# Sample attention on dilated caches: four sequences side by side instead of four steps

## The edit

- The four 32-row parts of the bank now stand for four sequences, and the rows inside a part hold two sequences of 4 steps and 2 heads. The first group's tile is streamed once per sequence for all its steps, with 8 query columns in one weight tile. Four windows are taken together in 9 quads (they took 12).
- The ring is refilled in fours: the four windows of a call are released by one count, and windows 8 to 11, values 6 to 9, windows 12 to 15 and values 10 to 13 follow one another in the ring.
- In TensorE's order, four key windows (it was one) now stand ahead of the last bit count, and the other four ahead of the ties. Projection 27 is cut at 3 and 7 of its 8 steps by the ties and by the mask (it was cut at 2, by the mask alone).
- The tables of steps and sequences, and the copies that lay out queries and probabilities, follow the new layout.

```diff
@@ -41,7 +41,7 @@
 
 
 QCZ0 = 14
-NWIN = 3 * NB * NQ
+NWIN = NB + 2 * NB * NQ
 QCZ = 32 * NWIN
 
 
...
@@ -97,7 +97,7 @@
 
 
 RING = ([("page", n) for n in range(KITEMS)] + [("window", n) for n in range(NB)] + [("value", n) for n in range(6)]
-        + [(kind, n + (NB if kind == "window" else 6)) for n in range(NB) for kind in ("window", "value")]
+        + [(kind, n + 4 * i + (NB if kind == "window" else 6)) for i in range(2) for kind in ("window", "value") for n in range(4)]
         + [("value", n) for n in range(6 + NB, NGRP)])
 PLACE = {_item: _at for _at, _item in enumerate(RING)}
 
...
@@ -106,10 +106,16 @@
 
     used, landed, total, n = [], [], [0] * NKV, 0
     for at, (kind, i) in enumerate(RING):
-        end = f"ks{i // 8}" if kind == "page" and i // 2 % 4 == 3 else {("window", NB - 1): "dk", ("window", 2 * NB - 1): "do",
-                                                                           ("value", NGRP - 1): "so"}.get((kind, i))
-        n += 0 if end else i % 2 if kind == "page" else 1
-        used.append((end, None) if end else ("kv_used", n + 1 - i % 2 if kind == "page" else n))
+        last = i % {"page": 2, "window": 4, "value": 1}[kind] == {"page": 1, "window": 3, "value": 0}[kind]
+        end = None
+        if kind == "page" and i // 2 % 4 == 3:
+            end = f"ks{i // 8}"
+        elif kind == "window" and i // 4 % 2 == 1:
+            end = "dk" if i < NB else "do"
+        elif (kind, i) == ("value", NGRP - 1):
+            end = "so"
+        n += 0 if end else last
+        used.append((end, None) if end else ("kv_used", n if last else n + 1))
         total[at % NKV] += 16 if kind == "window" else 64
         landed.append(total[at % NKV])
     return used, landed, total, n
...
@@ -365,6 +371,11 @@
         def half(h2):
             return slice(64 * h2, 64 * h2 + 64)
 
+        def window_blocks(tile, g, rows=slice(0, P)):
+            o = 32 * (NB + (g - 1) * NB * NQ)
+            return tile[rows, o:o + 32 * NB * NQ].rearrange("p (m n) -> p m n", n=32)
         def each(ap, m):
 
             return ap.unsqueeze(2).to_broadcast([ap.shape[0], ap.shape[1], m])
...
@@ -405,7 +416,7 @@
             s = at % NKV
             what, item = RING[at]
             if what == "window":
-                engine.dma_start(kv[:, s, 0:9 * P], a["dil"][layer, item]).then_inc(S[f"kv_in{s}"], 16)
+                engine.dma_start(kv[:, s, 0:9 * P], a["dil"][layer, item // NB * NB + SEQ_ORDER[item % NB]]).then_inc(S[f"kv_in{s}"], 16)
                 return
             rec, entry = (KREC, 4 * item) if what == "page" else (VREC, 4 * (KITEMS + item))
             pages = nc.values_load_multi_w_load_instructions(
...
@@ -578,12 +589,15 @@
                 for g in range(3):
                     for h2 in range(2):
                         q = ptile(QC + g, TP, T, half(h2)).rearrange("p (b q) -> p b q", q=NQ)
-                        place = qcz[half(h2), :].rearrange("p (g b q n) -> p g b q n", g=3, b=NB, n=32)[:, g, :, :, QCZ0 + h2]
+                        if g == 0:
+                            place = qcz[half(h2), 0:32 * NB].rearrange("p (b n) -> p b n", b=NB)[:, :, QCZ0 + h2:QCZ0 + 2 * NQ:2]
+                        else:
+                            place = window_blocks(qcz, g, half(h2)).rearrange("p (b q) n -> p b q n", q=NQ)[:, :, :, QCZ0 + h2]
                         pool.tensor_copy(place, q).then_inc(S["qcz_ready"], 1)
                 for g in range(3):
                     for h2 in range(2):
-                        q = ptile(QC + g, TP, T, half(h2)).rearrange("p (b q) -> p b q", q=NQ)
-                        pool.tensor_copy(qcbd[half(h2), g, :, h2:2 * NB:2], q.rearrange("p b q -> p q b")).then_inc(S["qcbd_ready"], 1)
+                        q = ptile(QC + g, TP, T, half(h2)).rearrange("p (c m) -> p c m", c=4)
+                        pool.tensor_copy(qcbd[half(h2), g, :].rearrange("p (c n) -> p c n", c=4)[:, :, h2:16:2], q).then_inc(S["qcbd_ready"], 1)
                 pool.wait_ge(S["qcz_ready"], nth(L, "qcz_ready", 6))
                 pool.wait_ge(S["qcbd_ready"], nth(L, "qcbd_ready", 6))
                 rope(12)
...
@@ -835,9 +849,14 @@
                     tokens("vc", tt, 256, 640)
                 for g in range(3):
                     act.wait_ge(filled("dp"), nth(L, "dp"))
-                    act.activation(pz.rearrange("p (g b q n) -> p g b q n", g=3, b=NB, n=32)[:, g, :, :, QCZ0:QCZ0 + 2],
-                                   bank_of("dp")[:, g * P:(g + 1) * P].rearrange("p (q n) -> p q n", n=32)[:, :, 0:2 * NB].rearrange(
-                                       "p q (b h) -> p b q h", h=2), ACT.Copy).then_inc(drained("dp") if g == 2 else chain.next(), 1)
+                    src = bank_of("dp")[:, g * P:(g + 1) * P].rearrange("p (c n) -> p c n", c=4)[:, :, 0:16]
+                    if g == 0:
+                        src = src.rearrange("p c (i n) -> p c i n", i=2)
+                        place = pz[:, 0:32 * NB].rearrange("p (c i n) -> p c i n", c=4, n=32)[:, :, :, QCZ0:QCZ0 + 2 * NQ]
+                    else:
+                        src = src.rearrange("p c (m h) -> p c m h", h=2)
+                        place = window_blocks(pz, g).rearrange("p (c m) n -> p c m n", c=4)[:, :, :, QCZ0:QCZ0 + 2]
+                    act.activation(place, src, ACT.Copy).then_inc(drained("dp") if g == 2 else chain.next(), 1)
                 act.wait_ge(filled("dpn"), nth(L, "dpn"))
                 act.activation(dsn, bank_of("dpn")[0:32, 0:384].rearrange("p (g n) -> p g n", g=3), ACT.Copy).then_inc(drained("dpn"), 1)
                 evac(29)
...
@@ -977,44 +996,40 @@
                                  ptile(QI + h // 2, qt * P, (qt + 1) * P, half(r % 2)), ptile(KI, 0, P * (qt + 1), half(r % 2)))
                     ins.then_inc(filled(f"pdots{qt}{r}"), 1)
 
-                def windows(item, out, columns, start, stop):
-                    b = item % NB
-                    at = PLACE["window", item]
-                    pe.wait_ge(S[f"kv_in{at % NKV}"], landed(L, at))
+                def windows(first, out, columns, start):
+                    i = first // 4 % 2
+                    places = [PLACE["window", first + c] for c in range(4)]
+                    for at in places:
+                        pe.wait_ge(S[f"kv_in{at % NKV}"], landed(L, at))
                     for g in range(3):
-                        for t in range(NQ):
-                            tile = 1 + (g - 1) * NQ + t if g else 0
-                            c = 32 * (g * NB * NQ + b * NQ + t) + QCZ0 - 2 * b
-                            ins = mm(out[32 * t:32 * t + 32, g * P:(g + 1) * P], columns[:, c:c + 32], kv[:, at % NKV, tile * P:(tile + 1) * P],
-                                     start=(start and b == 0 and g == 0), stop=(stop and b == NB - 1))
+                        for t in range(NQ if g else 1):
+                            for c, at in enumerate(places):
+                                b = 2 * c + i
+                                n = NB + ((g - 1) * NB + b) * NQ + t if g else b
+                                tile = 1 + (g - 1) * NQ + t if g else 0
+                                o = 32 * n + QCZ0 - 8 * i - 2 * t
+                                ins = mm(out[32 * c:32 * c + 32, g * P:(g + 1) * P], columns[:, o:o + 32], kv[:, at % NKV, tile * P:(tile + 1) * P],
+                                         start=(start and i == 0 and g == 0), stop=(i == 1))
                     return ins
 
-                def window_keys(b):
-                    if b == 0:
+                def window_keys(i):
+                    if i == 0:
                         pe.wait_ge(S["qcz_ready"], nth(L, "qcz_ready", 6))
                         pe.wait_ge(drained("dk"), before(L, "dk"))
-                    ins = windows(b, bank_of("dk"), qcz, True, True)
-                    if b < NB - 1:
-                        ins.then_inc(S["kv_used"], 1)
-                    else:
-                        ins.then_inc(filled("dk"), 1)
-                def window_values(b):
-                    if b == 0:
+                    windows(4 * i, bank_of("dk"), qcz, True).then_inc(filled("dk") if i else S["kv_used"], 1)
+                def window_values(i):
+                    if i == 0:
                         pe.wait_ge(drained("dp"), nth(L, "dp"))
                         pe.wait_ge(drained("dpn"), nth(L, "dpn"))
                         pe.wait_ge(drained("do"), before(L, "do"))
                         for g in range(3):
                             mm(bank_of("do")[:, g * P:(g + 1) * P], dsn[:, g, :], vtok[0:32, 2, 256 + g * P:256 + (g + 1) * P], start=(g == 0))
-                    ins = windows(NB + b, bank_of("do"), pz, False, False)
-                    if b < NB - 1:
-                        ins.then_inc(S["kv_used"], 1)
-                    else:
-                        ins.then_inc(filled("do"), 1)
```

(35 more changed lines are left out.)

## What the kernel has to compute

```python
DEC_BATCH, DEC_SEQ = 8, 4
DIL_PATTERNS = ((128, 1), (512, 4), (2048, 16))   # window, dilation; 2 heads each, HEAD_DIM 64

def dilated_mix(qs, ks, vs, q_indices):
    outs, lses = [], []
    for (win, dil), q, k, v, qidx in zip(DIL_PATTERNS, qs, ks, vs, q_indices):
        n_keys = win // dil + 1
        idx = qidx[:, None] - dil * jnp.arange(n_keys)[None, :]
        kg, vg = k[:, idx], v[:, idx]
        s = jnp.einsum('bqhd,bqnhd->bqhn', q, kg).astype(jnp.float32) * (HEAD_DIM ** -0.5)
        lse = jax.nn.logsumexp(s, axis=-1)
        p = jnp.exp(s - lse[..., None])
        outs.append(jnp.einsum('bqhn,bqnhd->bqhd', p, vg))
        lses.append(lse)
    alpha = jax.nn.softmax(jnp.stack(lses, axis=0), axis=0)
    return jnp.concatenate([o * a[..., None] for o, a in zip(outs, alpha)], axis=2)
```

## The kernel as it stood

| | before |
|---|---|
| time, median of 3 (lowest to highest) | 655.52 us (652.36 to 656.72) |
| span of the profiled execution | 654.0 us |
| TensorE busy | 609.3 us, 93% |
| TensorE weight loads busy | 426.8 us, 65% |
| VectorE / GpSimd / ScalarE busy | 54% / 41% / 27% |
| DMA packets moved | 198.38 MB, mean 303 GB/s |
| chain that ended last, by engine | PE 71%, DMA 14%, VectorE 5%, ScalarE 4% |

### Its profile

One profiled execution on the slowest core, in us unless ns is written; L12 is line 12 of the kernel. 1 busy time (PEld: TensorE's weight loads), 2 busy tenths in 40 slices (PEclk: granted clock), 3 DMA queues, 4 the chain that ended last, 5 costly groups with the idle time before them and its releaser, 6 DMA issues.

```text
span 654.0 us, 13776 instructions
## 1 busy us (share of the span) xinstructions
PE 609.3 (93%) x4870; PEld 426.8 (65%) x4870; DVE 353.3 (54%) x1058; ACT 175.6 (27%) x433; POOL 267.8 (41%) x460
## 2 busy tenths in 40 slices
PE   5999999999998978999999999899999898799993
PEld 3766555767775755667777665577677766466772
DVE  3774645766766626334257565566566844433403
ACT  3025332322214112351111352222322231126201
POOL 0507541655435675342000474146452667641000
PEclk9999999988997988999999999999889899889998
DMA  8879999999958799987967799999996978995061
GB/s 302 304 277 342 369 370 402 402 381 325 340 152 296 235 379 361 299 280 258 399 223 252 258 369 368 388 399 367 358 329 220 302 245 302 370 358 186 28 269 72
DMA packets 71606, 198.38 MB, mean 303 GB/s; under 512 B 11537, under 2 KB 40370, under 8 KB 67442
## 3 DMA queue, kind: packets, MB, share of 16 engines
q1 hardware_dynamic: 49682, 99.99, 44.0%
q0 software_dynamic: 21856, 97.50, 41.6%
HBM read 189.30 MB, written 52.00 MB: 369 GB/s over the span
## 4 chain that ended last, share of the span: by engine, by line
PE 71%; DMA 14%; DVE 5%; ACT 4%; SPq 3%; issue 2%; ACTq 0%; DVEq 0%; POOLq 0%; POOL 0%
PE bank L881 68%; DMA kv<-in_kk 8%; DMA kv<-in_vv 5%; PE bank L926 3%; SPq L415 2%; DVE st L2041 1%; ACT srow L822 1%; ACT shared L716 1%; DVE shared L1682 1%; ACT shared L733 1%; DVE st L1688 1%; DVE srow L2035 1%; DMA x<-in_x 1%; DVE xn L2117 0%; SPq L411 0%
## 5 line engine op out<-in xcount | busy, mean ns | idle before, releaser
L881 PE MATMUL bank<-xn,w 128*128 128x288 f32 x1120 | 299.9, 423 | 0.0
L881 PEld LDWEIGHTS bank<-xn,w 128*128 128x128 f32 x1120 | 212.0, 195 | 71.8 <-issue 15.2
L415 POOL DMA_DIRECT2D kv<-in_vv x160 | 86.3, 540 | 64.6 <-PE bank L881 35.3
L415 POOL DMA_DIRECT2D kv<-in_kk x128 | 69.0, 539 | 104.3 <-issue 54.7
L669 ACT ACTIVATE pt<-bank 128x288 f32<-128x288 f32 x48 | 19.7, 410 | 218.2 <-PE bank L881 218.2
L881 PE MATMUL bank<-pt,w 128*128 128x288 f32 x256 | 64.9, 407 | 0.0
L881 PEld LDWEIGHTS bank<-pt,w 128*128 128x128 f32 x256 | 48.3, 190 | 13.6 <-issue 0.8
L508 POOL DMA_DIRECT2D out_keep<-in_buf x48 | 25.3, 531 | 66.7 <-PE bank L881 66.7
L881 PE MATMUL bank<-kv,pt 128*32 128x256 f32 x512 | 39.4, 421 | 12.8 <-DMA kv<-in_vv 12.0
L1559 DVE TENSOR_SCALAR_CACHE_REDUCE hit<-sc,tb 128x516 bf16<-128x516 f32 x62 | 46.5, 750 | 2.2
L881 PE MATMUL bank<-kv,qz 128*32 128x256 f32 x512 | 34.3, 385 | 0.0
(11 more groups left out here) (246 smaller groups left out, 810.7 us busy)
## 6 DMA issues: line engine op xcount, KB each, us to landing
w<-in_w SPq DMA_DIRECT2D x86, 512.0 KB, 8.4
out_keep<-in_buf POOLq DMA_DIRECT2D x16, 2044.0 KB, 14.6
kv<-in_kk SPq DMA_DIRECT2D x128, 160.0 KB, 8.5
kv<-in_kk POOLq DMA_DIRECT2D x128, 160.0 KB, 5.8
kv<-in_vv POOLq DMA_DIRECT2D x160, 128.0 KB, 5.3
kv<-in_dil SPq DMA_DIRECT2D x24, 576.0 KB, 7.2
kv<-in_vv SPq DMA_DIRECT2D x96, 128.0 KB, 4.9
out_keep<-in_buf POOLq DMA_DIRECT2D x16, 508.0 KB, 7.6
```

The source lines that it names most:

```text
L415: engine.dma_start(kv[:, s, r * rec:(r + 1) * rec], a["kk" if what == "page" else "vv"][bass.ds(page + layer * N_POOL, 1)].rearrange("o p ...
L881: return pe.matmul(out, lhsT, rhs, start=start, stop=stop, skip_group_check=True, **k)
```

## Expected

TensorE was taken to bound only through the chain shared with VectorE (keys stage) and the DMA queues (values stage). 2 x 1.15 + 0.7 = 3 us slower, less about 1 us for earlier value requests, gave 657.5 us, range 651 to 662.

## On the chip

Run time went up by 0.63%.

| | before | after |
|---|---|---|
| time, median (lowest to highest) | 653.99 us (650.12 to 659.12) | 657.89 us (654.94 to 661.95) |
| span of the profiled execution | 654.0 us | 655.6 us |
| TensorE busy | 609.3 us | 604.3 us |
| matmuls | 4870 | 4678 |
| bytes moved | 198.38 MB | 198.35 MB |

The ratio is 1.0063, with a 95% interval of 1.0044 to 1.0082: TensorE's busy time fell by 5.0 us and the kernel is 0.6% slower.

A forecast was written before the change was run, and what follows sets the result against it.

The forecast's parts named there:

- The arithmetic saved: Whole kernel: a quarter of 0.70 us on each of 32 windows, 5.6 us of matmul work over both layers.
- little of it on the path: Keys and values stages: the saved matmul work mostly becomes longer waits, for the softmax and for values.
- four windows took 2.1 us: Keys stage, ahead of the last bit count: four windows at 0.52 us each, 2.1 us instead of 0.8.
- The keys stage: Last bit count 1.3 us later behind four windows; mask matmuls at about 196.4 instead of 195.25, 1.15 us later per layer.
- Its term in the sum: Keys stage of both layers: the later mask matmuls cost 2 x 1.15 us.
- The values stage: DMA share 1.04 from 236.0 to 246.4 us, so what TensorE saves there becomes waiting for values.
- asking for four windows at once: Values stage: windows 12 to 15 requested together, about 2 us later than their first was; 0 to 1 us lost per layer.
- earlier requests for values: Values stage: GpSimd shares its slow issue of values with SyncE, so requests go out earlier; about 1 us gained.
- the -0.3 us: Values stage, both layers: 0.7 us of loss for windows requested together, less about 1 us for earlier value requests.
- The way to the other side: Value waits due to GpSimd's issue, cleared by four-fold release: about 7 of 12.0 us back against 2.3 lost, near 651 us.

## Review

### Why the prediction held, and which of its steps did not

**The main cause of the 0.6%.** The change asks for the values in another order. The ring's windows and value groups (of 512 KB each) now follow one another in fours, so the groups 10 to 13 are split over the queues of SyncE and GpSimd. Before, GpSimd issued all four and behind them, in the same queue, the 1.5 MB store of the sample states. Now GpSimd reaches this store sooner (236.54 us instead of 238.68; counted from the first value window, 1.3 us sooner), in a stretch in which the DMA share is 1.03. Group 12, on the other queue, was issued by 234.83 and used at 246.41, 11.6 us later; in the old kernel it was issued by 236.00 and used at 243.27, 7.3 us later. TensorE stands still for it for 4.20 us (4.12 in layer 1), where the old kernel stood for it for 2.80 us (not at all in layer 1), and works on at the lower clock. Two runs show the cause. With the ring alternating again and all else as changed, the kernel took 646.9 us instead of 657.9, 0.9888 of the old time (0.9839 to 0.9937) instead of 1.0063: without the new order of the ring, the change is a gain of 1.1%. With the ring as changed and the store issued behind GpSimd's next six groups of values, it took 644.7 us, and the stop of 4.20 us shrank to 0.18. Both edits together gave 647.4, no less than either alone, so they act mostly on the same cost. Whether it is more the other queue or the earlier moment of the store that delays group 12 was not tried apart.

**How much of it is the change's.** The same move of the store in the old kernel gave a ratio of 0.9867 (647.0 us). So the store costs the old kernel 1.3%, where the stop for group 16 went away with it, and the changed one 2.3% (0.9828 against 1.0063). The difference is 1.0%, with a noise of about 0.7%. With the store out of the way the change is worth -0.4%, which is within the noise.

**The arithmetic saved** was forecast as 5.6 us of matmul work that goes away, little of it on the path. TensorE's busy time fell by 5.0 us, and four windows took 2.1 us as forecast. That little of it lies on the path holds for the kernel as changed. It does not hold for the values stage (from the first value window to the transposes of the prompt's probabilities) as such: with the store later, it is 5.2 us shorter with the change than without it (65.1 against 70.3 us over both layers, one execution each). That is more than the 2.8 us that the value windows can save, so stops and clock have a part in it.

**The keys stage.** The forecast was that four windows ahead of the last bit count put the mask matmuls off by 1.15 us. They came 1.03 us later, and so did the transposes behind the softmax, in both layers when counted from the first key window. This mechanism was right. Its term in the sum, 2.3 us for two layers, did not show in full in the profiled execution: up to the first value window layer 1 is 0.71 us longer and layer 0 is 0.86 us shorter. The old kernel's layer 0 ran slowly behind its wait of 2.21 us:

```profile
203.00:210.00 7.00, 6.20 (x45) 3.90 (x49) 4.78 (x20) 4.56 (x9) 1.80 (x2) 0.60 0.77 268
```

Its granted clock was 0.60 from 203 to 210 us; in the changed kernel it was 0.76 from 204.08 to 210.09. With the last count put ahead of all key windows, the changed kernel took 654.5 us, a ratio of 0.9998 instead of 1.0063. Of this, 1.2 us are seen in the keys stage and 1.85 us in the values stage of layer 0. So this order costs time too, but with the ring alternating the same edit brought only 0.95 us more (646.0 against 646.9), within the noise.

**The values stage** is where a step failed. The prediction took the stage as bound by the DMA queues, put 0 to 1 us of loss per layer on asking for four windows at once, and then took off 1 us "for earlier requests for values, whose slow issue GpSimd now shares with SyncE". The last term has the wrong sign. Sharing the issue did bring the requests forward (group 13 was issued by 235.9 instead of 238.7), but it took group 12 out of the queue in which the store stands behind it and brought the store forward as well. The stage came out 2.4 us longer instead of 0.3 us shorter. The windows being asked for together was a real wait, 2.92 and 3.00 us where there was none, and so more than the 0 to 1 us; but it is 2.99 us too in the run with the later store (644.7 us), and 4.51 us in the one with the alternating ring (646.9 us). It is not what made the kernel slower.

That the forecast of 657.5 us lies so near the measured 657.9 is luck in two ways. It was 2.0 us on top of the 655.5 us of three runs; in the longer set the kernel before took 654.0, so the slowdown was 3.9 us, twice the forecast. And two errors cancel: a keys stage that cost less in the profiled execution than the 2.3 us, and a values stage that cost more than the -0.3 us. The way to the other side that was named, waits that are due to GpSimd's slow issue and that the shared issue clears, is not what happened: the shorter times come from giving all these values back to GpSimd, or from taking the store out of their way.

**What stops and clock each have in it.** With the store later, the values stage of layer 0 is 6.6 us shorter. TensorE's stops in it fell from 7.1 us (2.92 and 4.20) to 4.5 (2.99, 0.62, 0.18 and 0.68). The rest is mostly clock: the two groups behind the stop for group 12 took 3.84 and 5.47 us before the edit and 2.12 and 4.04 us after it. The two stores are 1536 and 192 KB and the stretch moved 378 GB/s, so moving them out of it frees about 4.7 us of its transfers (an estimate from these numbers). The page "DMA: Bandwidth & Descriptors" of the Trainium skill, section "Queues, rings and completion order", says that each DMA engine takes turns between the queues that have work for it. The rows fit it: group 12 on SyncE's queue, issued 2.07 us ahead of the store on GpSimd's, lands at 246.4 us and the store at about 246.7; with the values on the store's own queue, ahead of it, TensorE did not wait for them in layer 0 and waited 0.43 us in layer 1. That the changed kernel moves its bytes in 74676 packets instead of 71606 is not the cost by itself: the run with the store later has the same 74676 and is the fastest. Whether it makes the values on SyncE's queue give way to the store was not tried.

### What to carry to other kernels

When a ring's order is changed, look at which queue each item moves to and at what else that queue's engine issues next. An engine with less to issue sends its next transfer earlier, and if that is a large store that nobody waits for, it shares a full stretch with loads that somebody does wait for. Try such a store behind the loads before judging the change: here that was worth 1.3% to the old kernel and 2.3% to the changed one, and nothing that can be seen to the changed one with the alternating ring. And judge a change of layout apart from the ring order that comes with it: with the new order the change lost 0.6%, with the old order it gained 1.1%.

### What the runs showed of the hardware that was not expected

- In this kernel a stop of TensorE was paid twice. After the 4.20 us stop the group norm's eight matmul records took 3.84 us and projection 31 took 5.47 us, against 2.12 and 4.04 us in the run with the store later, where the stop was 0.18 us: 3.15 us on top. The granted clock was 0.62 on average over the 11 us behind the stop, a mix of its two levels of 2.4 and 1.2 GHz, and 1.00 over the same work in the other run. The page "TensorE: Matmul & The Clock Gate" of the Trainium skill, section "Part 1: The HAM clock gate (the "warmup" mystery)", says that the lower clock is the default and that activity lifts it; these rows, in which the slow stretches stand behind the idle ones, agree.
- The order of the transfers and the queue that each one takes moved the kernel by 11 us (1.0063 of the old time against 0.9888 with the alternating ring) at equal bytes, with the share of the DMA engines at 1.03 and 1.04 in the stretch.
